# Own tokens in one slot and all eight heads in one inverse step, in a hybrid encoder layer on eight cores

### Which function is being tuned?

```python
def gated_delta_rule(q, k, v, g, beta):
    """S_t = exp(g_t) (I - beta_t k_t k_t^T) S_{t-1} + beta_t k_t v_t^T ;  o_t = S_t^T q_t"""
    # per chunk of 64 tokens, 8 heads, key and value dimension 64
    gc = jnp.cumsum(g, axis=-1)
    decay = jnp.exp(jnp.where(lower, gc[..., :, None] - gc[..., None, :], -jnp.inf))
    kb = k * beta[..., None]
    L = jnp.where(strict, jnp.einsum('bhncd,bhnmd->bhncm', kb, k) * decay, 0.0)
    A = L + jnp.eye(C, dtype=f32)
    rhs = jnp.concatenate([v * beta[..., None], kb * jnp.exp(gc)[..., None]], axis=-1)
    sol = lax.linalg.triangular_solve(A, rhs, left_side=True, lower=True, unit_diagonal=True)
    ...
    def step(state, inp):
        v_new = ui - jnp.einsum('bhcd,bhde->bhce', wi, state)
        o = jnp.einsum('bhcd,bhde->bhce', qi, state) + jnp.einsum('bhcm,bhme->bhce', qki, v_new)
        state = state * jnp.exp(gl)[..., None, None] + jnp.einsum('bhcd,bhce->bhde', ki, v_new)
        return state, o
# o = rmsnorm(forward + backward, out_g) * silu(z)
```

### Which lines change?

The own tokens take one slot: its lower 64 partitions run the forward chunk, its upper 64 the backward chunk, over the same 64 tokens; the two neighbour tokens get a one-token update in separate steps (edge_*). Slots go from six to five. A unit is a whole slot of 8 heads; each bank of 512 columns holds one product of all heads. Products X and Y have a bank each, and successive products alternate between the two row halves. beta is folded into a decay factor for the own slot's and the others' keys. The output's sum of squares is taken by a product with ones behind the transpose. Slots start 8 stages apart.

```diff
-DQ_W = HALF + CHUNK + 2 * HALO + 3
+DQ_W = T + 2 * HALO
-SLOTS = 6
+SLOTS = 5
-LANE_APART = 7
+LANE_APART = 8
 def slot_stages(s):
-    units = [(s, hb) for hb in range(2)]
-    stages = [[("decs",) + u for u in units], [("dec",) + u for u in units], [("levw",) + u + (0,) for u in units]]
+    stages = [("decs", s), ("dec", s), ("levw", s, 0)]
     for l in range(1, LEVELS):
-        stages += [[("levw",) + u + (l,) for u in units], [("levy",) + u + (l,) for u in units]]
-    return stages + [[("uw",) + u for u in units]] + ([[("mn",) + u for u in units]] if s >= 2 else [])
+        stages += [("levw", s, l), ("levy", s, l)]
+    return stages + [("uw", s)] + ([("mn", s)] if s else [])
...
-    lane = lane_stages((2, 3, 4, 5, 0, 1), LANE_APART)
+    lane = lane_stages((1, 2, 3, 4, 0), LANE_APART)
...
-    for s in range(2):
-        lane += [[("scanv", s, hb) for hb in range(2)], [("scans", s, hb) for hb in range(2)]]
...
-    order += [("osum",)] + fill + [("oT",)]
+    for st in (("scanv",), ("scans",), ("edge_o",), ("oT",), ("oss",)):
+        order.append(st)
+        n = len(fill) if st == ("oss",) else {"scanv": 5, "scans": 5, "edge_o": 2, "oT": 3}[st[0]]
+        order += fill[:n]
+        del fill[:n]
+    order += [("y2",)]
...
+            def levw(s, l):
+                f, b = D_FIRST[st], buffer(s)
+                if l == 0:
+                    x_bank, y_bank = d_claim(f), d_claim(f + 1)
+                    pe.wait_ge(nm_made, of_nth(st) + 1)
+                    for g in range(2):
+                        moving = nm[half_rows[g], b, 0].rearrange("p h c -> p (h c)")
+                        mm(y_bank[half_rows[g], :], const("ident64", half_rows[g]), moving, start=True, stop=True)
+                        for h in range(4 * g, 4 * g + 4):
+                            for hf in range(2):
+                                r = half_rows[hf]
+                                last = mm(x_bank[r, h * CHUNK:(h + 1) * CHUNK], nm[r, b, 0, h, :], const("ident64", r), start=True, stop=True)
+                    last.then_inc(d_full, 2)
+                    return
+                bank = d_claim(f)
+                pe.wait_ge(nm_made, of_nth(st) + 1)
+                evacuated(x_fill(s, l - 1))
+                for h in range(DH):
+                    for g in range(2):
+                        last = mm(bank[half_rows[g], h * CHUNK:(h + 1) * CHUNK], nm[half_rows[g], b, l % 2, h, :], yx[half_rows[g], b, 1, h, :], start=True, stop=True)
+                last.then_inc(d_full, 1)
...
-            def levy(s, hb, l):
-                f, b = D_FIRST[st], unit_no(s, hb)
-                bank = d_claim(f)
-                keep_clock(bank)
-                evacuated(D_FIRST[("levw", s, hb, l)])
-                for i in range(HB):
-                    for hf in range(2):
-                        r = slice(64 * hf, 64 * hf + 64)
-                        last = mm(bank[r, i * CHUNK:(i + 1) * CHUNK], wx[r, b, i, :], yx[r, b, 0, i, :], start=True, stop=True)
-                        if l < LEVELS - 1:
-                            last = mm(bank[r, 256 + i * CHUNK:256 + (i + 1) * CHUNK], yx[r, b, 0, i, :], wx[r, b, i, :], start=True, stop=True)
-                last.then_inc(d_full, 1)
+            def levy(s, l):
+                f, b = D_FIRST[st], buffer(s)
+                banks = [d_claim(f + i) for i in range(2 if l < LEVELS - 1 else 1)]
+                evacuated(D_FIRST[("levw", s, l)])
+                evacuated(y_fill(s, l - 1))
+                for h in range(DH):
+                    cols = slice(h * CHUNK, (h + 1) * CHUNK)
+                    if l < LEVELS - 1 or s:
+                        for g in range(2):
+                            r = half_rows[g]
+                            last = mm(banks[0][half_rows[g], cols], yx[r, b, 0, h, :], wx[r, b, h, :], start=True, stop=True)
+                    if l < LEVELS - 1:
+                        for g in range(2):
+                            r = half_rows[g]
+                            last = mm(banks[1][r, cols], wx[r, b, h, :], yx[r, b, 0, h, :], start=True, stop=True)
...
+                last.then_inc(d_full, len(banks))
...
+            def uw(s):
+                f, b = D_FIRST[st], buffer(s)
+                evacuated(x_fill(s, LEVELS - 1))
+                pe.wait_ge(kk_made, of_nth(st) + 1)
+                if s:
+                    bank = d_claim(f)
+                    for h in range(DH):
+                        for r in half_rows:
+                            last = mm(bank[r, h * CHUNK:(h + 1) * CHUNK], yx[r, b, 1, h, :], dec[r, b, 1, h, :], start=True, stop=True)
+                    last.then_inc(d_full, 1)
+                    return
...
 # VectorE behind levy
-                    n = 2 if l < LEVELS - 1 else 1
-                    y = yx[:, b].rearrange("p a h c -> p (a h c)")[:, 0:n * HB * CHUNK]
-                    evacuated(f_level(s, hb, l - 1))
-                    free(v.tensor_tensor(y, y, filled(f)[:, 0:n * HB * CHUNK], ALU.subtract), f)
+                        evacuated(x_fill(s, l - 1))
+                        free(v.tensor_tensor(yx[:, b, 1], yx[:, b, 1], heads(filled(f)[:, :]), ALU.subtract), f)
+                        if l < LEVELS - 1:
+                            evacuated(y_fill(s, l - 1))
+                            free(v.tensor_tensor(yx[:, b, 0], yx[:, b, 0], heads(filled(f + 1)[:, :]), ALU.subtract), f + 1)
```

More of the change, by code:

```diff
@@ L102, in core_constants @@
     direction = np.zeros((SLOTS, 2), int)
-    direction[0], direction[1] = (0, 1), (1, 0)
-    for s in range(2, SLOTS):
+    direction[0] = (0, 1)
+    for s in range(1, SLOTS):
         for h in range(2):
-            direction[s, h] = where[2 * (s - 2) + h][1]
+            direction[s, h] = where[2 * (s - 1) + h][1]
     parts = {"ident": np.eye(P), "exchange": np.pad(np.eye(T)[::-1], ((0, P - T), (0, 0)))}
@@ L116, in core_constants @@
         for h in range(2):
[L117 to L123, removed]
+            use[direction[s, h], CHUNK * h:CHUNK * h + CHUNK, s] = s == 0 or 2 * (s - 1) + h < OTHERS
+    use[1, CHUNK, SLOTS - 1] = core > 0
+    use[0, CHUNK + 1, SLOTS - 1] = core < CORES - 1
     parts["upto"], parts["after"] = np.concatenate(upto, 1), np.concatenate(after, 1)
@@ L294, in walk_order @@
     fill = flat(fill)
-    lane = lane_stages((2, 3, 4, 5, 0, 1), LANE_APART)
-    first = next(i for i, stage in enumerate(lane) if ("mn", 5, 1) in stage) + 1
+    lane = lane_stages((1, 2, 3, 4, 0), LANE_APART)
+    first = next(i for i, stage in enumerate(lane) if ("mn", SLOTS - 1) in stage) + 1
     for k, st in enumerate([("state0",)] + [("chain", k) for k in range(1, OTHERS)]):
         lane.insert(first + 2 * k, [st])
-    for s in range(2):
-        lane += [[("scanv", s, hb) for hb in range(2)], [("scans", s, hb) for hb in range(2)]]
     lane = sum(lane, [])
@@ L455, in encoder_layer @@
         e_in = after("e_in", [P, 2, SLOTS, DH])
+        edge = after("edge", [P, 12, 2, 4])
         akv_n = after("akv_n", [P, 3, 2 * ATTN_KV])
@@ L537, in encoder_layer @@
         yd = after("yd", [P, 4, T])
+        oc = after("oc", [P, 4, T])
+        osq = after("osq", [P, 4, T])
         tg = after("tg", [T, 2, 512])
@@ L624, in heads, with buffer, x_fill, y_fill @@
             return ap.rearrange("p (h d) -> p h d", d=64)
-        def unit_no(s, hb):
-            return 2 * (s % 2) + hb
+        def buffer(s):
+            return NTH[("decs", s)] % 2
         def of_nth(st):
             return NTH[st]
-        def f_level(s, hb, l):
-            return D_FIRST[("levy" if l else "levw", s, hb, l)]
+        def x_fill(s, l):
+            return D_FIRST[("levy" if l else "levw", s, l)]
+        def y_fill(s, l):
+            return x_fill(s, l) + 1
+        half_rows = [slice(0, CHUNK), slice(CHUNK, P)]
+        edges = slice(0, T, T - 1)
         def last_piece(st):
@@ L734, in _ @@
                 if st == ("oT",):
-                    sync.wait_ge(o_scaled, 1)
+                    for i in range(3):
+                        fs = D_FIRST[("scans",)] + i
+                        sync.wait_ge(d_free[fs % D_N], fs // D_N + 1)
                     sync.dma_start(xo[:], W["xs"][0, HALO:HALO + T, :]).then_inc(xo_in, 16)
@@ new lines, in uw @@
+            def uw(s):
[9 more added lines that the diff above has]
+                    return
+                bank, w_banks = d_claim(f), [d_claim(f + 1 + hf) for hf in range(2)]
+                for h in range(DH):
+                    q, o = half_rows[h % 2], (h // 2) * CHUNK
+                    for r in half_rows:
+                        mm(bank[r, h * CHUNK:(h + 1) * CHUNK], yx[r, b, 0, h, :], dn_nat[r, TILES, h * 64:h * 64 + 64], start=True, stop=True)
+                    for hf in range(2):
+                        r = half_rows[hf]
+                        last = mm(w_banks[hf][q, o:o + CHUNK], dec[r, b, 0, h, :], yx[r, b, 0, h, :], start=True, stop=True)
+                last.then_inc(d_full, 3)
@@ L947, in uw, with mn @@
```

(177 more changed lines are left out.)

441 lines of the change are left out of this document (170 added, 271 removed).

### What did one profiled run look like?

How to read it: one execution, slowest core, us unless ns; L and a number is a source line. 1 busy time by engine, 2 the same in 40 slices (tenths; PEclk the granted TensorE clock), 3 DMA queues, 4 the chain that set the end, 5 groups by cost and what they waited for, 6 DMA issues and landing times. The chain is left out here.

```text
span 579.7 us, 14607 instructions; the slowest of 8 cores (566.4 to 579.7 us)
## 1 busy us (share of the span) xinstructions
PE 501.9 (87%) x6128; PEld 375.7 (65%) x6128; DVE 372.2 (64%) x673; ACT 254.6 (44%) x460; POOL 204.8 (35%) x216
## 2 busy tenths in 40 slices
PE   1699999958997999997888958999996777898997
PEld 1599999947775876875666746777774444454541
DVE  2948983570365657545386473867589668899950
ACT  4627833561443333352232232543435334866640
POOL 0320001135218429349437242711205306376500
PEclk9789996665798999998899997999999779799999
DMA  8943222210232222142121121653777468599992
GB/s 208 331 157 111 73 73 73 79 66 1 95 126 75 75 75 75 56 124 90 39 76 39 38 73 39 234 169 113 287 233 289 156 205 295 200 334 328 341 313 106
DMA packets 23734, 85.11 MB, mean 147 GB/s; under 512 B 2649, under 2 KB 3569, under 8 KB 23541
## 3 DMA queue, kind: packets, MB, share of 16 engines
q1 hardware_dynamic: 23669, 84.18, 43.8%
HBM read 83.63 MB, written 0.27 MB: 145 GB/s over the span
## 5 line engine op out<-in xcount | busy, mean ns | idle before, releaser
L1503 DVE TENSOR_TENSOR w_lo<-raw,w_hi 128x1024 fp32r<-128x1024 f32 x53 | 72.1, 1364 | 67.9 <-ACT w_hi L1249 67.9
L2024 POOL TENSOR_TENSOR nm<-nn,cst 128x256 f32<-128x256 f32 x72 | 56.2, 781 | 62.3 <-PE d_bank L925 27.5
L1249 ACT CAST w_hi<-raw 128x1024 fp32r<-128x1024 f32 x53 | 55.1, 1043 | 43.0 <-PE g_bank L863 22.2
L936 PEld LDWEIGHTS d_bank<-yx,wx 64*64 64x64 f32 x960 | 52.0, 137 | 11.1 <-issue 11.0
L936 PE MATMUL d_bank<-yx,wx 64*64 64x64 f32 x960 | 57.1, 226 | 0.0
L1786 DVE TENSOR_TENSOR yx<-yx,d_bank 128x512 f32<-128x512 f32 (+1 forms) x60 | 36.3, 629 | 27.5 <-PE d_bank L938 25.4
L938 PE MATMUL d_bank<-wx,yx 64*64 64x64 f32 x768 | 48.9, 222 | 0.0
L938 PEld LDWEIGHTS d_bank<-wx,yx 64*64 64x64 f32 x768 | 46.0, 139 | 0.0
L925 PEld LDWEIGHTS d_bank<-yx,nm 64*64 64x64 f32 x960 | 31.5, 138 | 20.2 <-issue 13.8
L925 PE MATMUL d_bank<-yx,nm 64*64 64x64 f32 x960 | 35.9, 225 | 8.9 <-issue 4.7
L841 PE MATMUL g_bank<-hT_hi,w_hi 128*128 128x274 f32 (+1 forms) x160 | 40.2, 318 | 1.3 <-DVE hT_lo L1554 1.3
(11 more groups left out here) (401 smaller groups left out, 1275.4 us busy)
## 6 DMA issues: line engine op xcount, KB each, us to landing
raw<-in_stream SPq DMA_DIRECT2D x77, 512.0 KB, 4.2
raw_more<-in_stream SPq DMA_DIRECT2D x27, 512.0 KB, 6.1
raw_late<-in_stream SPq DMA_DIRECT2D x25, 512.0 KB, 6.9
raw_chain<-in_stream SPq DMA_DIRECT2D x15, 512.0 KB, 6.7
xt<-in_xs SPq DMA_DIRECT2D x5, 512.0 KB, 10.8
cst<-in_consts SPq DMA_DIRECT2D x1, 1776.5 KB, 19.5
mx<-in_mem SPq DMA_DIRECT2D x1, 1024.0 KB, 7.6
bias<-bias_rows SPq DMA_DIRECT2D x1, 664.1 KB
```

The costliest lines, as they stand in the source:

```text
L936: last = mm(bank[r, i * CHUNK:(i + 1) * CHUNK], wx[r, b, i, :], yx[r, b, 0, i, :], start=True, stop=True)
L1249: copy(hi_of(u), raw_of(u)).then_inc(hi_made, 1)
L1503: v.tensor_tensor(lo_of(u), raw_of(u), hi_of(u).bitcast(F), ALU.subtract).then_inc(lo_made, 1)
L2024: say(g_.tensor_tensor(nm[:, b, l % 2], nn[:, b], four(pair_mask(l)), ALU.mult), nm_made)
```

### How long did it take before?

| | before |
|---|---|
| time, median of 3 (range) | 580.91 us (580.6 to 583.39) |
| span of the profiled execution, slowest core | 579.7 us |
| spans of the 8 cores | 566.4 to 579.7 us |
| TensorE busy | 501.9 us (87%) |
| VectorE busy | 372.2 us (64%) |
| ScalarE / GpSimd busy | 254.6 / 204.8 us |
| DMA | 85.11 MB, mean 147 GB/s |

### What was predicted before the run?

TensorE was taken to bound the delta-rule lane. Work removed, 37 us surely to 72 with faster alternation, was taken as 70; less 28 given back to waits and output path, 42 us gained: 539 us, 512 to 562 in 8 of 10 cases.

### What happened to the run time?

Change in run time: -2.9%.

| | before | after |
|---|---|---|
| time, median (range) | 580.75 us (579.21 to 583.39) | 563.65 us (562.72 to 563.98) |
| span profiled, slowest core | 579.7 us | 560.7 us |
| TensorE busy | 501.9 us | 474.2 us |
| VectorE / GpSimd busy | 372.2 / 204.8 us | 350.5 / 170.7 us |

The ratio is 0.9705, 95% interval 0.9669 to 0.9741: 17.1 us faster, where 42 were forecast, and just outside the range given (512 to 562). Some executions of every kernel here are slower as a whole, at a lower granted clock; the ratios leave them out.

The account below looks back on a forecast made before the run.

Parts of the forecast that it names:

- TensorE sets the lane's time: Delta-rule lane, roughly 135 to 435 us: TensorE busy 38.13 of 40 us between 200 and 240 us, VectorE only about 27.5.
- One sixth of the level products: Level products in the lane: one of six slots goes, so 24 us of their 141.9 us on TensorE.
- Alternating the row half: Y and X level products: alternation takes records from 61 to 37 ns, another 35 us at most.
- a middle value of 70 us: TensorE work removed, 37 us surely and 72 with faster alternation; 70 taken, less 28 given back, 42 gained.
- the 37 called sure: TensorE work surely removed: 24 level products, 9 uw, 10 own-token scan and its uw, less 6 for added products.
- The products behind the inverse (uw): uw in other cores' slots: folding beta leaves one product per head instead of two; about 9 of 7.9 + 7.7 us goes.
- 28 us were to be given back: Lane and output: exposed waits of about 0.5 us over 46 stages give back 23 us, the serial output path about 5.
- The stages behind the lane: Stages behind 440 us, streaming up and down weights: should only move earlier.
- The way to a slower kernel: Lane levels: exposed ScalarE and VectorE round trips, 1.5 us over 46 stages, eat 69 us; ends near 586 us; slower 0.07.

### Why was the prediction right in direction and wrong in size?

The time was forecast to fall from 580.9 to 539 us, since TensorE sets the pace of the delta-rule lane and one slot of six goes. It fell to 563.65. The main cause of the gain is the missing slot: with the decay, inverse and uw steps of one own-token slot left out of the kernel before, it took 558.2 us (ratio 0.9622, 0.9567 to 0.9677), and its lane was 264.0 instead of 287.2 us. The main cause of the shortfall against the forecast is that work was priced by adding overlapping busy times; the second is a new wait of 15.0 us ahead of the lane, which costs 10.0 us of the time. In measured times: 22.6 us for the slot, 4.5 for all the rest of the change, less 10.0 for the wait, make 17.1.

Point by point:

- TensorE sets the lane's time: right. Its busy time there fell by 25.1 us (261.1 to 236.0) and the lane by 26.6 us (287.2 to 260.6).
- One sixth of the level products was to be 24 us: the sum of 141.9 us was too large. The groups of X and Y (48.9 and 57.1 us) alternate and overlap, so their 1728 records took between 1728 x 29 ns = 50 us (an estimate at full clock) and 57.1 us (the longer group, which holds the other's time), and not 106.0. With the third group's 35.9 that is 86 to 93 us, a sixth of which is 14 to 16. Leaving out a slot's decay, score, inverse and uw steps together took 23.1 us of TensorE, near the 24 by luck, as decay and score steps were not in the sum.
- Alternating the row halves was to bring another 35 us: this step failed, and it is the largest. The 61 ns a record against 37 were the same double counting; in both kernels a group of four records starts every 0.117 us. With only this reordering put into the kernel before, it took 581.37 us, a ratio of 0.9999 (0.9958 to 1.0039). The Trainium skill's Perfetto Trace Analysis (Identifying the Most-Contended Engine) says that matmul busy time is a poor measure of how close TensorE is to its limit, because matmuls are pipelined; the trace agrees that they are, with records of 218 ns that start every 29 ns. The Trainium skill's TensorE: Matmul & The Clock Gate (Wait — 56ns, not 53.3ns?) has small matmuls never start less than about 25 ns apart; the 29 ns here lie just above that. By that figure, as an estimate, the 1440 records left could gain 1440 x 4 ns = 6 us at most, and not 35.
- The work to go was taken at "a middle value of 70 us": the sum ran from 37 us sure to 72 with the faster alternation, so 70 counted nearly all of the step that failed. The middle of the two is 54.5 us, which with 28 given back makes 554 us. Measured, TensorE's busy time fell by 25.1 us in the lane and 27.7 in all, less even than the 37 called sure.
- The products behind the inverse (uw) were to lose 9 us: mis-sized by the same sum. In the timeline before, one slot's 64 records of these two groups take 2.1 us, 8.3 us for four slots, not 15.6; after, the one group that is left takes 4.6 us. That is 3.7 us.
- 28 us were to be given back, 23 of them to waits exposed by wide units and 5 on the output path: wrong. In the lane, time in which TensorE was not busy went from 26.1 to 24.6 us. The output path, from the start of the last scan product of the own slots to the first product that uses the DeltaNet output, ran from 440.3 to 452.2 us before and from 420.7 to 433.3 after, edge products included: 0.7 us longer, not 5. This error hid part of the others, and that the forecast missed by 25 us and not by more is luck: 45 us less work went than the 70 counted, 28 us were not given back, 10 us were lost to the new wait, and 42 - 45 + 28 - 10 = 15 us is near the 17.1 measured.
- The stages ahead of the lane have no term in the sum, and so were taken to stay as they are: they did not. The new product for the norm of the two neighbour tokens' keys stands ahead of the projection akv (the window attention's keys and values) in TensorE's order, and its input stands behind the norm of all other keys in VectorE's. So akv, which used to fill the time of that norm, now follows it with its 10.9 us. With that product moved behind akv and nothing else changed, the kernel took 553.67 us instead of 563.65. The kernel's order has both steps, and they were not followed on both engines.
- The stages behind the lane were said only to move earlier: right. From the first product with the DeltaNet output to the end it was 127.5 us before and 127.4 after.
- The way to a slower kernel, 1.5 us of exposed round trip in each of 46 stages, did not come: the same 24.6 us hold all the time in which TensorE was not busy in the lane.

The stretches as measured, in the profiled executions: 26.6 us from the lane and 2.8 behind it, less 10.3 ahead of it and 0.1 at the start, are 19.0 us of span; the medians differ by 17.1 us. What remains open is how the 4 us between the lane with one slot left out (264.0 us) and the lane of the changed kernel with its edge product moved (260.0 us) divide among wide units, the narrower uw (3.7 us by its group), the shorter scan and the edge products. The wide units were never run alone, so only their sum with the others is known to be small.

### What carries over to other kernels?

Before busy times of two groups are added, look at the timeline: small products of two source lines that alternate overlap, and each line's busy time then holds the other's. Price such work by the distance from start to start (here 29 ns a record at a granted clock of 1.00), and a whole stage by its ends. And when a change puts a small step into the fixed order of an engine that walks in order, find its producer in the producer's own order: a product of four records held TensorE for 15.0 us because its 8 columns stood behind a whole norm on VectorE, and moving it in the order brought 10 us.

### What did the runs show of the hardware?

- 64x64 products on the two row halves start on the mean every 29 ns a record (two records a product) whether two successive products share a row half or not, at a granted clock of 1.00, the 2.4 GHz level. The Trainium skill's TensorEngine Tiling (Array Packing), Key Properties, has different tiles load weights and multiply in parallel; records of 218 ns at this distance do not speak against it, but they do not show it either, as the order made no difference and no run here took the second row half away.
- Two VectorE operations on 128x8 elements took 1.00 us each at 122.1 and 123.2 us, one between them 0.16 us, while GpSimd scaled keys:

```profile
120.16 4.05 POOL L2070 TENSOR_TENSOR dn_nat<-dn_nat,st_d 128x512 f32<-128x512 f32 x3 [13.63 <-DVE st_d L1624]
```
